# A two-layer decoder kernel: clock-keeping matmuls, token numbers in two parts, spread attention passes, and expert weights in halves

## The diff under test

Four edits. SyncE loads the gate and up weights of experts 30 and 31 in two halves each, and TensorE waits for the second halves between the fourth and fifth step of the pass. TensorE computes the token numbers of gathers 2 and 3 in the middle of expert 0's gate/up pass, and VectorE converts them in two parts. At the start of layer 1's mixer 13 keeper matmuls stand ahead of the first transposes and 3 behind each tile's transposes. In the attention, VectorE's sum over compressed blocks is cut into four parts after units 2 to 5, its transposes and their evacuation move from unit 5 to unit 8, and the passes of values move to the units in `VALUES_AT`.

```diff
+        VALUES_AT = {9: (0,), 10: (1,), 11: (2,), 12: (3,), 13: (4,), 14: (5,), 15: (6,), 16: (7,), 18: (8,), 20: (9,), 22: (10,)}
+        EVAC_AT = {11: 0, 13: 1, 17: 2}
...
+                def in_by_halves(e, r):
+                    sp.wait_ge(S["gu_done"], NE * L + e - 2)
+                    srcs = expert_srcs(L, e)
+                    for h in range(2):
+                        for k in range(2):
+                            n = EXP_BASE[L] + 3 * r + k
+                            dst = ring[:, slot_of(n), 2048 * h:2048 * h + 2048].rearrange("p (k c) -> p k c", k=4)
+                            sp.dma_start(dst, srcs[k][:, 4 * h:4 * h + 4]).then_inc(full[slot_of(n)] if h else S[f"half{k}_{e}"], 16)
...
-                expert_loads(30, 0, (0, 1))
+                in_by_halves(30, 0)
                 expert_loads(29, 2, (2,))
-                expert_loads(31, 1, (0, 1))
+                in_by_halves(31, 1)
...
-                pool.wait_ge(S["toks_ready"], L + 1)
                 for i in range(4):
+                    pool.wait_ge(S["toks_ready"], 2 * L + i // 2 + 1)
                     pool.indirect_dma_start(xg[i], None, x_rows[L], ...)
...
+                keep_clock(13)
                 for t in range(NT):
                     transpose_x(t, 3 + t)
+                    keep_clock(3, 1)
...
-                    if n == 5:
+                    if n == 8:
                         pe.wait_ge(S["pc_ready"], 1)
...
-                    if n == 6:
-                        values(0)
-                        values(1)
-                    if n == 7:
-                        values(2)
-                    if n >= 8 and n % 2 == 0:
-                        values(n // 2 - 1)
+                    for p in VALUES_AT.get(n, ()):
+                        values(p)
...
+                def tokens(i):
                     for t in range(NT):
                         last = mm(bank[1][:, 128 + i:129 + i], pick[:, t, 128 * i:128 * i + 128], tok[:, t:t + 1], ...)
+                    if i % 2:
+                        last.then_inc(S["toks_ps"], 1)
+                pe.wait_ge(S["pick_ready"], 2 * L + 2)
+                tokens(0)
+                tokens(1)
...
-                def gate_up(wg, wu, s, window=xw):
+                def gate_up(wg, wu, s, window=xw, between=None):
                     for k in range(KT):
+                        if k == 4 and between:
+                            between()
...
+                def expert_in_halves(e, r):
+                    pe.wait_ge(S["xw_ready"], e + (NE - 1) * L)
+                    for k in range(2):
+                        pe.wait_ge(S[f"half{k}_{e}"], 16 * (L + 1))
+                    def rest():
+                        for k in range(2):
+                            arrive(EXP_BASE[L] + 3 * r + k, 10, KT)
+                    wg, wu = [ring[:, slot_of(EXP_BASE[L] + 3 * r + k), :].rearrange("p (k c) -> p k c", k=KT) for k in range(2)]
+                    gate_up(wg, wu, S["gu_done"], between=rest)
...
+                def late_tokens():
+                    pe.wait_ge(S["toks_ready"], 2 * L + 1)
+                    tokens(2)
+                    tokens(3)
...
-                gate_up(arrive(EXP_BASE[L], 0, KT), arrive(EXP_BASE[L] + 1, 0, KT), S["gu_done"], xsT[:, :, 0:WIN])
+                gate_up(arrive(EXP_BASE[L], 0, KT), arrive(EXP_BASE[L] + 1, 0, KT), S["gu_done"], xsT[:, :, 0:WIN], late_tokens)
...
-                    if n == 3:
-                        blocks_sum()
-                    if n in (7, 9, 17):
-                        evac_o((7, 9, 17).index(n))
+                    if 2 <= n <= 5:
+                        blocks_sum(n - 2)
+                    if n in EVAC_AT:
+                        evac_o(EVAC_AT[n])
...
+                dve.wait_ge(S["toks_ps"], 2 * L + 1)
+                v.tensor_copy(toks[:, 0:2], bank[1][:, 128:130]).then_inc(S["toks_ready"], 1)
                 settle()
                 step(v.tensor_copy(offi[0:1, :], offw[0:1].rearrange("p w e -> p (w e)")))
                 settle()
                 v.tensor_copy(mxi[0:1, 0:1], rt[0:1, 736:737]).then_inc(S["offs_ready"], 1)
+                dve.wait_ge(S["toks_ps"], 2 * L + 2)
+                v.tensor_copy(toks[:, 2:4], bank[1][:, 130:132]).then_inc(S["toks_ready"], 1)
```

More of the change, by code:

```diff
@@ L170, in program @@
         S = {n: sem(n) for n in (
-            "hot_zeroed x0T_half0 x0T_half1 wbd_loaded unit0_part0 unit0_part1 unit0_part2 consts_loaded x_loaded params_loaded router_loaded rbias_loaded gb1_loaded gb2_loaded "
+            "half0_30 half1_30 half0_31 half1_31 hot_zeroed x0T_half0 x0T_half1 wbd_loaded unit0_part0 unit0_part1 unit0_part2 consts_loaded x_loaded params_loaded router_loaded rbias_loaded gb1_loaded gb2_loaded "
             "l1small_loaded pads_zeroed z0_done z0_act z0_dve xc_ready softplus_e softplus_done gate_ps gate_sig "
@@ L746, in moe @@
                         last.then_inc(S["first_ps"], 1)
-                pe.wait_ge(S["pick_ready"], 2 * L + 2)
-                for i in range(4):
+                def tokens(i):
                     for t in range(NT):
@@ L752, in moe @@
                                   start=(t == 0), stop=(t == NT - 1))
-                last.then_inc(S["toks_ps"], 1)
+                    if i % 2:
[3 more added lines that the diff above has]
+                tokens(1)
                 def turn_rows(i):
@@ L883, in moe @@
                 experts(7, 9)
-                expert_in(30, 30, 0)
+                expert_in_halves(30, 0)
                 expert_down(29, 29, 0)
@@ L887, in moe @@
                 expert_out(29)
-                expert_in(31, 31, 0)
+                expert_in_halves(31, 1)
                 expert_down(30, 30, 0)
@@ L1402, in own_rows, with blocks_sum @@
                                         own.unsqueeze(2).to_broadcast([128, 8, 64]), ALU.mult).then_inc(S["vbd_ready"], 1)
[L1404 to L1418, removed]
+                def blocks_sum(part):
+                    if part == 0:
+                        dve.wait_ge(S["pc_exp"], 1)
+                        step(v.tensor_tensor(pc, pc, cmp_mul.unsqueeze(2).to_broadcast([128, NT, NH, NB]), ALU.mult))
+                    elif part == 1:
+                        settle()
+                        step(v.tensor_reduce(cmx, pc, axis=AX.X, op=ALU.add))
+                        settle()
+                        step(v.tensor_scalar(cmx, cmx, TINY, None, ALU.max))
+                    elif part == 2:
+                        settle()
+                        step(v.reciprocal(cmx, cmx))
+                        settle()
+                        dve.wait_ge(S["gl_evac"], 4)
+                        step(v.tensor_tensor(cmx, cmx, gates[:, :, :, 0], ALU.mult))
+                    else:
+                        settle()
+                        v.tensor_tensor(pc, pc, cmx.unsqueeze(3).to_broadcast([128, NT, NH, NB]), ALU.mult).then_inc(S["pc_ready"], 1)
                 def evac_o(B):
@@ L1552, in moe @@
                 v.tensor_copy(xsT[:, 4:8, 0:WIN], bank[3][:, 0:4 * WIN].rearrange("p (c s) -> p c s", c=4)).then_inc(S["first_dve"], 1)
-                dve.wait_ge(S["toks_ps"], L + 1)
-                v.tensor_copy(toks[:, :], bank[1][:, 128:132]).then_inc(S["toks_ready"], 1)
+                dve.wait_ge(S["toks_ps"], 2 * L + 1)
+                v.tensor_copy(toks[:, 0:2], bank[1][:, 128:130]).then_inc(S["toks_ready"], 1)
                 settle()
```

## What the kernel has to compute

```python
for layer in range(DEPTH):
    x = _layernorm(DN_ALPHA * x + mixers[layer](x), *norms1[layer])
    x = _layernorm(DN_ALPHA * x + _hier_moe(x, *moes[layer]), *norms2[layer])

def expert_block(args):          # for every block of one expert's tokens
    xb, eb = args
    h = jax.nn.silu(xb @ w_gate[eb]) * (xb @ w_up[eb])
    return h @ w_down[eb]

# attention, per block of 128 queries
o_c = einsum(p_c, vcmp)          # p_c: softmax over compressed blocks
o_s = einsum(p_s, vsel)          # p_s: softmax over selected blocks
o_w = einsum(p_w, vwb)           # p_w: softmax over the window
o = gb[..., 0:1] * o_c + gb[..., 1:2] * o_s + gb[..., 2:3] * o_w
```

## The kernel as it stood

| | us |
|---|---|
| median of three runs | 1254.32 |
| the profiled execution, its own time | 1257.12 |
| its span | 1255.1 |
| TensorE (PE) busy | 1185.5 |
| VectorE (DVE) busy | 275.7 |
| ScalarE (ACT) busy | 206.3 |

### Profiler output for the unedited kernel

How to read it: one execution, slowest core, us unless ns; L and a number is a source line. 1 busy time by engine, 2 the same in 40 slices (tenths; PEclk the granted TensorE clock), 3 DMA queues, 4 the chain that set the end, 5 groups by cost and what they waited for, 6 DMA issues and landing times.

```text
span 1255.1 us, 14676 instructions
## 1 busy us (share of the span) xinstructions
PE 1185.5 (94%) x5574; PEld 524.1 (42%) x5574; DVE 275.7 (22%) x814; ACT 206.3 (16%) x482; POOL 83.6 (7%) x125
## 2 busy tenths in 40 slices
PE   8999999999997999987999899989999997999985
PEld 7866533333332333333446656533333332333332
DVE  3425311111111111113133635211111110111113
ACT  1401111011010100111123642110110110101101
POOL 0000100000000000000100430100000000000000
PEclk9999999999998999999999899999999998999998
DMA  9974699999999999999983026699999999999993
GB/s 352 408 321 168 255 390 422 428 429 428 428 428 427 428 428 427 431 427 398 297 271 135 1 90 252 264 415 430 429 428 429 428 429 425 428 429 428 428 429 137
DMA packets 51373, 452.54 MB, mean 361 GB/s; under 512 B 4240, under 2 KB 8400, under 8 KB 26752
## 3 DMA queue, kind: packets, MB, share of 16 engines
q1 hardware_dynamic: 47904, 440.55, 85.5%
q0 software_dynamic: 2704, 9.23, 2.2%
q10 hardware_dynamic: 720, 2.12, 0.4%
HBM read 448.74 MB, written 3.15 MB: 360 GB/s over the span
## 4 chain that ended last, share of the span: by engine, by line
PE 77%; DMA 13%; ACT 4%; DVE 4%; issue 2%; POOL 0%; SPq 0%; DVEq 0%; POOLq 0%; ACTq 0%
PE bank L768 30%; PE bank L779 14%; DMA ring<-in_l_expert_w_up 11%; PE bank L788 8%; PE bank L529 6%; PE bank L474 4%; PE bank L501 4%; ACT work L1105 2%; PE bank L492 1%; PE bank L841 1%; PE bank L655 1%; DMA work<-x_rows,ints 1%; PE bank L627 1%; PE bank L769 1%; PE bank L743 1%
## 5 line engine op out<-in xcount | busy, mean ns | idle before, releaser
L768 PE MATMUL bank<-ring,work 128*64 128x512 f32 x1024 | 456.6, 599 | 24.9 <-issue 12.8
L769 PE MATMUL bank<-ring,work 128*64 128x512 f32 x1024 | 456.8, 600 | 0.0
L768 PEld LDWEIGHTS bank<-ring,work 128*64 128x64 f32 x1024 | 136.3, 138 | 330.1 <-issue 327.8
L779 PE MATMUL bank<-ring,work 128*64 128x512 f32 x512 | 232.2, 596 | 5.9 <-DVE work L1560 5.9
L780 PE MATMUL bank<-ring,work 128*64 128x512 f32 x512 | 232.2, 597 | 0.0
L1560 DVE TENSOR_TENSOR work<-work,bank 128x256 f32<-128x256 f32 x64 | 26.9, 421 | 626.3 <-ACT work L1097 626.3
L788 PE MATMUL bank<-work 64*128 64x512 f32 x512 | 127.2, 615 | 9.9 <-DVE work L1588 2.1
L769 PEld LDWEIGHTS bank<-ring,work 128*64 128x64 f32 x1024 | 136.5, 138 | 0.0
L1101 ACT ACTIVATE work<-bank 128x512 f32<-128x512 f32 x62 | 37.0, 597 | 591.4 <-PE bank L769 591.4
L779 PEld LDWEIGHTS bank<-ring,work 128*64 128x64 f32 x512 | 70.0, 138 | 150.3 <-issue 143.5
L423 POOL COPY work<-work 128x512 f32 x62 | 38.1, 615 | 803.8 <-PE bank L769 759.8
(11 more groups left out here) (239 smaller groups left out, 738.1 us busy)
## 6 DMA issues: line engine op xcount, KB each, us to landing
ring<-in_l_expert_w_gate SPq DMA_DIRECT2D x64, 2048.0 KB, 21.6
ring<-in_l_expert_w_up SPq DMA_DIRECT2D x64, 2048.0 KB, 25.8
ring<-in_l_expert_w_down SPq DMA_DIRECT2D x64, 2048.0 KB, 28.0
ring<-in_l_w_in SPq DMA_DIRECT2D x9, 2048.0 KB, 19.7
ring<-in_l_w_out SPq DMA_DIRECT2D x2, 2048.0 KB, 20.8
ring<-in_l_w_out SPq DMA_DIRECT2D x8, 512.0 KB, 16.6
ring<-in_l_w_in SPq DMA_DIRECT2D x4, 512.0 KB, 7.6
work<-in_l_ln_g POOLq DMA_DIRECT2D x4, 512.0 KB, 10.7
```

Source lines behind the costliest of these rows:

```text
L768: mm(bank[4][0:64, :], window[:, k, :], wg[:, k, :], start=(k == 0), stop=(k == KT - 1))
L769: last = mm(bank[4][64:128, :], window[:, k, :], wu[:, k, :], start=(k == 0), stop=(k == KT - 1))
L779: mm(bank[6][0:64, :], hin[:, k, :], wd[:, k, 0:512], start=(k == 0), stop=(k == 3))
```

## On the chip

The kernel now needs 0.64% less time.

| | median us | runs | lowest to highest |
|---|---|---|---|
| before, beside it | 1254.72 | 7 | 1253.79 to 1257.76 |
| after | 1248.45 | 7 | 1243.01 to 1251.90 |

The ratio after/before is 0.9936, 95% interval 0.9922 to 0.9950: 8.0 us faster, 6.3 to 9.8. Put on 1254.32 us that is about 1246.3 us. The ratio is taken over all the runs and not from the two medians, which stand 6.3 us apart (0.9950). Run side by side once more, the whole change gave 0.9941 (0.9926 to 0.9956). The profiled execution after took 1248.63 us, its span is 1246.6 us.

What follows compares the result with a forecast made beforehand. The prediction took the weight stream, about 428 GB/s, to bound both expert stages. From 1254.3 us it subtracted 5.2, 3, 4 and 0.2 us to reach about 1242 us, between 1237 and 1248, with faster at 0.94.

Steps and rivals of the forecast that it cites:

- Halves: End of both expert stages: TensorE's two last waits go, later weights land in time; 2.6 us a layer, 5.2 in all.
- Keepers: Start of layer 1: thirteen matmuls fill TensorE's idle time and hold its clock; 3 us, about 1 from the transposes.
- Attention: Layer 1's attention: split block sums let scores run on, values begin hardly earlier; 4 us back of some 6.5 lost.
- Token numbers: Before the row gathers: split takes 0.88 us off their way, gate/up pass ends when it did; 0.1 us a layer.
- The way to no gain that was named: Attention units 2 to 8: thinner matmul work holds clock at 0.50, costing 14 us, about 1256 us; given little weight.

## Looking back

### Why the prediction was right in direction and half again too large

The kernel became faster by 8.0 us (ratio 0.9936, interval 0.9922 to 0.9950) where 12.3 us were forecast. The main cause of the outcome is the end of the two expert stages: loading the gate and up weights of experts 30 and 31 in halves gives about 3.9 us by the chains and 3.5 us measured alone (ratio 0.9972, interval 0.9961 to 0.9982). Next come the keeper matmuls (matmuls whose result is not used) at the start of layer 1's mixer with 2.7 us in their stretch, and the new order of the attention with 1.6 us. These make 8.2 us, read from one trace before and one after. That this sum comes so near the measured 8.0 us is partly luck: averages over all eight traces give 2.8, 2.5 and 1.4 us, 6.7 in all, and the four parts measured alone add up to 11.9 us (3.5, 5.5, 1.4 and 1.5 for the token numbers).

**Halves: forecast 5.2 us, found 3.9.** The forecast was that TensorE, which waits for whole up weights at the end of a layer because the stream (428 GB/s) is slower than it is, would lose both of its last waits, and that the later weights would still land in time. The waits at experts 30 and 31 did go; that the later weights land in time is the step that failed. In the kernel before, the normalization starts 18.8 us behind the landing of expert 31's up weight (587.55 - 568.76; 1243.38 - 1224.59). With halves TensorE is so early that it waits 1.2 us for the next weight in the stream, the down weight of expert 30, and the normalization starts 11.9 us behind that landing (584.88 - 572.96; 1234.84 - 1222.91). That weight lands 2.1 MB / 428 GB/s = 4.9 us behind the up weight. So a layer gains 18.8 - 4.9 - 11.9 = 2.0 us. Averages over all traces are lower: from the restart of the weight stream to the normalization, eight expert stages with whole loads took 444.9 us and eight with halves 443.5 us, 1.4 us less (six of these eight also have the split of the token numbers). A finer cut of gate and up would meet the same landing (that was not tried). Of this rate the Trainium skill ("DMA: Bandwidth & Descriptors", section "Where 436 GB/s comes from") says that 435.2 GB/s is the ceiling of the ports into SBUF; the 428 to 430 GB/s of these stages agree with a stream that has no room left. The same section says that for transfers from HBM the HBM side binds, at about 358 GB/s a core; this stream comes from HBM and runs on one core at 428 GB/s, so here the measurement decides.

**Keepers: forecast 3 us, found 2.7.** The forecast was that TensorE's clock falls while it waits for the normalization, and that 13 matmuls ahead of the first transposes hold it. Before, TensorE idled 3.4 us and then ran at 0.50 (1.2 GHz) until about 599 us; with the keepers the granted clock is 1.00 throughout, and the transposes and sixteen matmuls take 1.32 and 7.13 us in place of 1.98 and 9.19. The term that was too large is the transposes: about 1 us was put down for them, and they gave 0.66. That TensorE goes to 1.2 GHz when idle and comes back with work is also what the Trainium skill says ("TensorE: Matmul & The Clock Gate", section "What's actually happening"); this trace agrees. Nothing is given back: from the end of these matmuls to the first scores all eight traces take 78.6 us. The price varies with the execution, as the clock falls at different moments: from the normalization to the first scores it is 93.6 to 94.8 us in the five traces without keepers and 91.9 to 92.0 us in the three with them, so they save 1.6 to 2.9 us, 2.5 on average. With the keepers alone the kernel gained 5.5 us (ratio 0.9956, five runs), but in the whole change they were worth 2.0 us (1249.50 us without, 1247.78 us with). The surplus of the first number is not explained; it is no larger than the scatter told of in the last section.

**Attention: forecast 4 us, found 1.6.** The forecast was that VectorE's block sums, cut in four, would let the scores run on, that the matmuls of the values, now from unit 9 of the 24 on, would begin hardly earlier than before, and that 4 of some 6.5 lost us would come back. The step that failed is when the values begin: 27.3 us behind the last transposes ahead of the scores, in place of 23.5 us, 3.8 us later. From there to the picks of layer 1 it takes 74.5 us in place of 80.0, so 5.4 us come back, as the values are spread and hardly wait; 5.4 - 3.8 leaves 1.6. The cause of the late start is that the values wait for unit 8, and units 2 to 8 are not paced by TensorE alone. In the windows at 692, 694 and 698 us VectorE is busy for 1.4 to 1.9 and ScalarE for 2.0 of every 2 us. The chain that leads to the first values is VectorE's and GpSimd's from 687.8 to 693.4 us, TensorE's to 697.7 us, and ScalarE's alone from there to 704.0 us, with the exponentials and the last evacuation that the values need. TensorE's three long waits for GpSimd's scaling are no part of the difference: they took 3.6 us, and 3.8 us before. The fall of the clock was forecast and happened (0.50 for 6.8 us, 10.2 before). How much of the late start it causes was not measured by itself. An estimate from the chain: its scores and transposes from 693.5 us on took 1.09, 2.01 and 1.06 us, and the same groups take 0.59, 1.06 and 0.59 us at full clock a few us later, so the clock can account for about 1.9 of the 3.8 us at most.

**Token numbers: forecast 0.2 us, whether it came is open.** These are the matmuls that turn the router's picks into row numbers for the gathers. The forecast was that moving half of them into expert 0's gate/up pass leaves its end, and with it the restart of the weight stream, where it was. It ends 0.24 us later (picks to restart 12.58 us before, 12.82 us with the split, in both layers), the first two gathers leave 0.9 us sooner and the last two 0.5 us later. Alone the split measured 0.9988 (0.9979 to 0.9997), 0.4 to 2.6 us faster. The eight traces hold something that could be behind it. In three of the eight stages without the split the granted clock fell to 0.50 for 3.4 us inside expert 0's gate/up pass, and the stream restarted 14.3 us behind the picks in place of 12.6. This happened in none of the eight stages with the split, so the averages are 13.2 us without and 12.8 us with it. Whether the split prevents it, or it was chance, was not tested.

**The way to no gain that was named** (the clock at half until the values are under way, 1256 us) did not come: by 700 us the clock was back, ahead of the first values at 704 us.

### What to carry to other kernels

When a stage is bound by a stream of loads, ask which landing ends it and what stands behind that landing. Here the finer load moved the bound to the next one in the stream, and the gain was the tail behind the old landing less the tail behind the new one less their distance: 18.8 - 11.9 - 4.9 = 2.0 us. Work moved off TensorE's critical spot paid here only as far as VectorE, GpSimd and ScalarE could follow (1.6 us of the 4 forecast): look at the busy shares of all of them in the windows where the mover wants to be early. The keeper matmuls in an idle stretch of 3.4 us were worth about the difference between the same matmuls at either clock (2.7 us in one pair of traces); one trace gives that only roughly, as five traces without them put it at 1.6 to 2.9 us.

### What the runs showed of the hardware that was not expected

- The same instructions at the start of the kernel, up to the picks of layer 0, took between 125.80 and 128.79 us in the eight traces taken. This scatter of 3 us is as large as the smaller parts of the change, which is why single spans mislead: without the keepers the trace has a span of 1245.6 us, with them 1246.5 us, while the medians stand the other way (1249.50 and 1247.78).
- From the restart of the weight stream to a layer's last normalization, eight stages with whole loads took 443.3 to 447.5 us and eight with halves 442.4 to 444.1 us. Most of that scatter arises within the first 75 us of a stage, while loads are still issued as TensorE frees their slots. In some traces the clock is at 0.50 for 3.4 us some 21 us behind the restart, behind a wait of 2.0 us for VectorE's product; the six stages with it average 444.7 us and the ten others 443.8 us.
- In the middle of each expert stage, at the branch for overflowing windows, TensorE stood still for 6.2 to 6.6 us in layer 0 in all eight traces. In layer 1 it did so for about 6 us in the five traces of kernels without the keepers, and for at most 0.9 us at a time in the three with them. Why was not looked into. It moves no time that can be seen: layer 1's stage with halves took 443.9 and 442.4 us with this pause and 443.3 and 443.3 us without it, since the stream sets its end.
